# Fewer convolution taps beside the first units, and the first head's query products made in two halves of the tokens

### Which function is being tuned?

```python
def conformer_conv(h, w_pw1, b_pw1, w_dw, b_dw, ln_g, ln_b, w_pw2, b_pw2):
    a, gate = jnp.split(h @ w_pw1 + b_pw1, 2, axis=-1)
    y = a * jax.nn.sigmoid(gate)
    y = lax.conv_general_dilated(y, w_dw[:, None, :], window_strides=(1,),
                                 padding=[(CONV_K // 2, CONV_K // 2)],
                                 dimension_numbers=('NWC', 'WIO', 'NWC'),
                                 feature_group_count=CONV_W) + b_dw
    y = jax.nn.silu(layernorm(y, ln_g, ln_b))
    return y @ w_pw2 + b_pw2
...
def peer_ffn(h, w_query, sub_keys, u_emb, v_emb):
...
    def one_chunk(ci):
        hc = lax.dynamic_slice_in_dim(h, ci * T_CHUNK, T_CHUNK, axis=1)
        q = (hc @ w_query).reshape(B, T_CHUNK, PEER_HEADS, 2, PEER_DKEY // 2)
        s = jnp.einsum('bthpd,hpnd->bthpn', q, sub_keys).astype(jnp.float32)
        s_top, i_top = lax.top_k(s, PEER_TOPK)
        cand = (s_top[..., 0, :, None] + s_top[..., 1, None, :]).reshape(B, T_CHUNK, PEER_HEADS, PEER_TOPK * PEER_TOPK)
        cand_idx = (i_top[..., 0, :, None] * PEER_NKEYS + i_top[..., 1, None, :]).reshape(cand.shape)
        g_s, pos = lax.top_k(cand, PEER_TOPK)
        e_idx = jnp.take_along_axis(cand_idx, pos, axis=-1)
        g = jax.nn.softmax(g_s, axis=-1)
        u = u_emb[e_idx]
        act = jax.nn.gelu(jnp.einsum('btd,bthkd->bthk', hc, u).astype(jnp.float32), approximate=False)
        return jnp.einsum('bthk,bthkd->btd', (g * act).astype(h.dtype), v_emb[e_idx])
```

### Which lines change?

Convolution: while the first units run, VectorE makes two taps beside a unit (four from the seventh on), and splits a weight unit one earlier, between two taps. Once two slices are finished, the last three run in turn rather than two. The means over the channels take the last two VectorE slices last. ScalarE loads its root table and splits the next weight unit before it empties the last tap results.

Last layer: the products of the first two query units are made for the first 128 tokens (with a column for the shift), then for the other 128; the first head's scores of the first half come directly behind the first. VectorE makes the first half's queries ahead of the normed tokens, four normed half slices, the first eight picks, then the other normed slices and the second half's queries, and then goes on with the routing. Query units 2 to 5 wait for all normed tokens, and the scores of the second half.

```diff
@@ -220,6 +220,7 @@
         raw_bank = [ps[4], ps[5]]
         xa = {n: HID[:, at:at + 2064].rearrange("p (k t) -> p k t", k=8)
               for n, at in (("mlp0", 2048), ("conv", 5104), ("mlp1", 2048), ("b2", 2048), ("ffn", 2048))}
+        xa_first = [HID[:, 2048 + 258 * k:2308 + 258 * k].rearrange("p (n t) -> p n t", n=2)[:, :, 0:128] for k in range(8)]
         a_of = {"mlp0": 1, "conv": 2, "mlp1": 3, "b2": 3, "ffn": 5}
         shifts = {n: sh[:, 2 * k:2 * k + 2] for k, n in enumerate(FIRST)}
 
@@ -247,6 +248,8 @@
                 row_tiles += new
             if (name, b, u) == ("w_in", 0, 3):
                 row_tiles += [("gmix", 0), ("gmix", 1)]
+            if name == "wq" and (b, u) == (0, 0):
+                dense_names += [("wq", 0, d, 0, "first tokens") for d in range(2)]
             dense_names += new
             used.append(new[-1])
         row_at = {name: i for i, name in enumerate(row_tiles)}
@@ -352,7 +355,7 @@
         xa_done = Steps(sem("act_x_scaled"), [(n, k) for n in FIRST for k in range(8)])
         shifted = Steps(sem("dve_shift_share"), [(n, d) for n in FIRST for d in range(2)])
         s_sig, s_sum = sem("act_first_gate"), sem("dve_last_squares")
-        hp_done = Steps(sem("dve_h_by_root"), range(8))
+        hp_done = Steps(sem("dve_h_by_root"), [(n, k) for n in range(2) for k in range(8)])
         s_rt, s_rtd, s_pq = sem("pe_root_turned"), sem("dve_rstd_of_tokens"), sem("dve_first_queries")
         n_sc = Steps(sem("dve_scaled"), [(n, k) for n in hs for k in range(8)])
         n_hi = Steps(sem("act_h_hi"), [(n, k) for n in hs for k in range(8)])
@@ -574,12 +577,14 @@
                     shift_columns(n, M[:, layer, 24 * half:24 * half + 8])
 
             def shift_columns(n, b):
-                affined.then_inc(ve.tensor_copy(xa[n][:, :, 256:258], b.unsqueeze(2).broadcast_to([128, 8, 2])), (n, "b"))
+                c = slice(128, 130) if n == "ffn" else slice(256, 258)
+                affined.then_inc(ve.tensor_copy(xa[n][:, :, c], b.unsqueeze(2).broadcast_to([128, 8, 2])), (n, "b"))
 
             def shift_share(n, d, bias=None):
 
-                V.wait_ge(*dense[raw_names(n)[d]])
-                s_, p = shifts[n][:, d:d + 1], raw_bank[d][:, 256:257]
+                V.wait_ge(*dense[("wq", 0, d, 0, "first tokens") if n == "ffn" else raw_names(n)[d]])
+                at = 128 if n == "ffn" else 256
+                s_, p = shifts[n][:, d:d + 1], raw_bank[d][:, at:at + 1]
                 shifted.then_inc(ve.tensor_copy(s_, p) if bias is None else ve.tensor_tensor(s_, p, bias, ALU.add), (n, d))
 
             def norm(n, a, b, r, start=0, end=10):
@@ -939,16 +944,19 @@
 
             chains, begun, given = [], set(), set()
 
+            def running():
+                return {kt for kt, _ in chains}
+
             def pump(n):
                 for _ in range(n):
                     for kt in CV:
-                        if len(chains) < 2 and kt not in begun and kt in given:
+                        if len(chains) < (3 if len(begun - running()) > 1 else 2) and kt not in begun and kt in given:
                             begun.add(kt)
-                            chains.append(taps(kt))
+                            chains.append((kt, taps(kt)))
                     if not chains:
                         return
                     c = chains.pop(0)
-                    if next(c):
+                    if next(c[1]):
                         chains.append(c)
 
             for s in range(4):
@@ -964,15 +972,15 @@
                                                                    op0=ALU.add, op1=ALU.mult), name)
                         given.add(kt)
                     unit(first["pw1", s] + u)
-                    if (s, u) == (0, 1):
-                        pump(2)
-                        ahead(raw_at["conv"] + 3)
-                        pump(2)
-                    else:
-                        pump(4)
+                    j = 4 * s + u
+                    pump(1 if j < 7 else 2)
+                    if j:
+                        ahead(first["pw1", 0] + min(15, j + (2 if j < 3 else 1)))
+                    pump(1 if j < 7 else 2)
             pump(200)
             V.wait_ge(s_mean, 1)
             V.wait_ge(*y_v[CV[-1]])
+            V.wait_ge(*y_v[CV[-2]])
             for kt in range(8):
                 ve.tensor_tensor(yc[:, kt, :], yc[:, kt, :], ps[7][:, 0:256], ALU.subtract).then_inc(s_cen, 1)
             for kt in range(8):
@@ -1138,24 +1146,33 @@
                 ve.tensor_tensor(s8[:, 0, :], s8[:, 0, :], s8[:, kt, :], ALU.add).then_inc(s_sum, 1)
             V.wait_ge(*r_root["ffn"])
             root = rr[:, norms.index("ffn") % 2, :]
-            for kt in range(8):
-                V.wait_ge(*xa_done["ffn", kt])
-                hp_done.then_inc(ve.scalar_tensor_tensor(out=hp[:, kt, :], in0=root, scalar=M[:, 2, 24 + kt:25 + kt],
-                                                         in1=xa["ffn"][:, kt, 0:256], op0=ALU.mult, op1=ALU.add), kt)
-            V.wait_ge(s_rt, 1)
-            ve.reciprocal(rt[:], ps[1][:, 0:4]).then_inc(s_rtd, 1)
-            for n in range(2):
+
+            def first_queries(n):
                 c = slice(128 * n, 128 * n + 128)
                 for d, name in enumerate(raw_names("ffn")):
                     if n == 0:
                         shift_share("ffn", d)
                         V.wait_ge(*shifted["ffn", d])
+                    elif d == 0:
+                        V.wait_ge(*dense[raw_names("ffn")[1]])
                     ins = ve.scalar_tensor_tensor(out=pq[:, d, c], in0=root[:, c], scalar=shifts["ffn"][:, d:d + 1],
-                                                  in1=raw_bank[d][:, c], op0=ALU.mult, op1=ALU.add)
+                                                  in1=(ps[0][:, 128 * d:128 * d + 128] if n else raw_bank[d][:, 0:128]), op0=ALU.mult, op1=ALU.add)
                     if n:
                         out_v.then_inc(ins, name)
                     else:
                         ins.then_inc(s_pq, 1)
+
+            def h_by_root(n, kts):
+                c = slice(128 * n, 128 * n + 128)
+                for kt in kts:
+                    V.wait_ge(*xa_done["ffn", kt])
+                    hp_done.then_inc(ve.scalar_tensor_tensor(out=hp[:, kt, c], in0=root[:, c], scalar=M[:, 2, 24 + kt:25 + kt],
+                                                             in1=xa_first[kt][:, n, :], op0=ALU.mult, op1=ALU.add), (n, kt))
+
+            first_queries(0)
+            V.wait_ge(s_rt, 1)
+            ve.reciprocal(rt[:], ps[1][:, 0:4]).then_inc(s_rtd, 1)
+            h_by_root(0, range(4))
 
 
             def best16(vals, idx, src, work):
@@ -1332,7 +1349,11 @@
 
             route = route_steps()
             V.wait_ge(s_const, 5)
-            for i in range(5):
+            next(route)
+            h_by_root(0, range(4, 8))
+            h_by_root(1, range(8))
+            first_queries(1)
+            for i in range(4):
                 next(route)
             for l in range(128):
                 dot(l)
@@ -1373,8 +1394,10 @@
             def scaled(n, kt):
 
                 S.wait_ge(*affined[n, "c" if n == "mlp0" and kt > 5 else "b"])
-                xa_done.then_inc(se.activation(xa[n][:, kt, 0:256], xT[:, kt, :], ACT.Copy,
-                                               scale=ab[:, a_of[n], kt:kt + 1]), (n, kt))
+                dst, src = xa[n][:, kt, 0:256], xT[:, kt, :]
+                if n == "ffn":
+                    dst, src = xa_first[kt], src.rearrange("p (n t) -> p n t", n=2)
+                xa_done.then_inc(se.activation(dst, src, ACT.Copy, scale=ab[:, a_of[n], kt:kt + 1]), (n, kt))
 
             def squares(n, kts):
 
@@ -1618,6 +1641,9 @@
                                                      bias=col["bpw1"][:, 8 + kt:9 + kt]), name)
             S.wait_ge(s_const, 4)
             for d in range(len(TAPS) + 8):
+                if d == len(TAPS):
+                    sqrt_next()
+                    ahead(first["pw2", 0])
                 if d >= 8:
                     S.wait_ge(s_tap, d - 7)
                 if d < len(TAPS):
@@ -1627,8 +1653,6 @@
                     kt = conv_emptied[d]
                     y_a.then_inc(se.activation(yc[:, kt, :], ps[4 + CP.index(kt)][:, 0:256], ACT.Identity,
                                                bias=col["bdw"][:, kt:kt + 1]), kt)
-            sqrt_next()
-            ahead(first["pw2", 0])
             for kt in range(8):
                 square("ln", kt)
             root("ln")
@@ -1846,6 +1870,7 @@
             G.wait_ge(s_mod, NM)
             gather(0)
             gather(1)
+            G.wait_ge(*out_v[raw_names("ffn")[1]])
             gather(2)
             for l in range(3, 128):
                 if l == 4:
@@ -1918,11 +1943,33 @@
                         if kt == 7:
                             dense.then_inc(mm, name)
 
+            def first_pair(n, kts):
```

(48 more changed lines are left out.)

### What did one profiled run look like?

One profiled execution on the slowest core, in us unless ns is written; L12 is line 12 of the kernel. 1 busy time (PEld: TensorE's weight loads), 2 busy tenths in 40 slices (PEclk: granted clock), 3 DMA queues, 4 the chain that ended last, 5 costly groups with the idle time before them and its releaser, 6 DMA issues.

```text
span 1520.7 us, 20247 instructions
## 1 busy us (share of the span) xinstructions
PE 1374.4 (90%) x7310; PEld 1006.7 (66%) x7310; DVE 1188.6 (78%) x2402; ACT 720.7 (47%) x1636; POOL 341.6 (22%) x312
## 2 busy tenths in 40 slices
PE   8999999999999999999999999998787687877776
PEld 3878899999897999999888855444332232322222
DVE  6977888887998689897787787778877777767645
ACT  4555565456476755556354444333433343333322
POOL 1100100001000100003001354444644354434440
PEclk9999999999999999999999999999999899999999
DMA  9764369998530489994433699999999999999995
GB/s 388 316 243 161 144 224 357 361 351 312 208 126 1 167 330 369 349 343 160 167 111 139 238 422 422 420 422 421 420 422 421 422 421 421 422 422 421 422 421 243
DMA packets 66341, 477.12 MB, mean 314 GB/s; under 512 B 7361, under 2 KB 7361, under 8 KB 9153
## 3 DMA queue, kind: packets, MB, share of 16 engines
q0 software_dynamic: 36864, 268.45, 42.5%
q1 hardware_dynamic: 29376, 207.37, 36.5%
q10 hardware_dynamic: 2, 0.01, 0.0%
HBM read 474.75 MB, written 1.05 MB: 313 GB/s over the span
## 4 chain that ended last, share of the span: by engine, by line
PE 52%; DMA 30%; DVE 10%; ACT 4%; issue 2%; POOL 1%; ACTq 0%; DVEq 0%; POOLq 0%
DMA ring<-in_uv,crow 11%; DMA row_x<-in_uv,crow 9%; PE ps L2344 7%; PE ps L1896 5%; PE ps L1897 5%; PE ps L1898 5%; DMA HID<-in_uv,crow 5%; PE ps L2213 3%; DMA ring<-in_um 3%; PE ps L2216 3%; PE ps L2215 3%; PE ps L2240 3%; PE ps L2357 2%; DVE WB L537 2%; PE ps L1929 2%
## 5 line engine op out<-in xcount | busy, mean ns | idle before, releaser
L537 DVE TENSOR_TENSOR WB<-ring,WB 128x1024 fp32r<-128x1024 f32 x208 | 256.0, 1233 | 46.7 <-ACT WB L1366 44.6
L1366 ACT ACTIVATE WB<-ring 128x1024 fp32r<-128x1024 f32 x208 | 218.5, 1052 | 120.4 <-PE ps L2216 87.0
L1896 PE MATMUL ps<-hH,WB 128*128 128x256 f32 x752 | 216.1, 287 | 5.3 <-DVE WB L537 3.3
L2344 PE MATMUL ps<-ring,P 128*128 128x512 f32 x376 | 175.1, 611 | 46.0 <-ACT P L1727 46.0
L1898 PE MATMUL ps<-hH,WB 128*128 128x256 f32 x752 | 213.4, 284 | 0.0
L1897 PE MATMUL ps<-hL,WB 128*128 128x256 f32 x752 | 213.3, 284 | 0.0
L1717 ACT ACTIVATE On<-On 128x2 f32<-128x2 f32 x126 | 25.6, 203 | 358.7 <-DVE On L1282 358.6
L522 DVE CUSTOM_DVE_ANT_0 ring<-ring,crow,cols 128x1024 f32<-128x1024 f32 x128 | 163.7, 1281 | 20.0 <-DMA ring<-in_um 19.8
L2344 PEld LDWEIGHTS ps<-ring,P 128*128 128x128 f32 x376 | 69.7, 193 | 149.3 <-ACT P L1727 77.2
L1282 DVE CUSTOM_DVE_ANT_0 ring<-ring,cT 128x1024 f32<-128x1024 f32 x94 | 114.5, 1225 | 62.9 <-DMA ring<-in_uv,crow 62.2
L1896 PEld LDWEIGHTS ps<-hH,WB 128*128 128x128 f32 x752 | 144.7, 192 | 7.9 <-DVE WB L537 4.3
(11 more groups left out here) (353 smaller groups left out, 2899.1 us busy)
## 6 DMA issues: line engine op xcount, KB each, us to landing
ring<-in_stream SPq DMA_DIRECT2D x112, 1024.0 KB, 6.1
ring<-in_um SPq DMA_DIRECT2D x66, 1024.0 KB, 7.5
ring<-in_wm SPq DMA_DIRECT2D x4, 1024.0 KB, 12.8
bias<-in_bias SPq DMA_DIRECT2D x2, 2048.0 KB, 15.4
HID<-in_um SPq DMA_DIRECT2D x4, 512.0 KB, 18.3
row_h<-in_stream SPq DMA_DIRECT2D x2, 1024.0 KB, 8.0
ring<-in_uv,crow POOLq DMA_INDIRECT x94, 27.5
xT<-in_xT SPq DMA_DIRECT2D x1, 1024.0 KB, 8.9
```

Source lines behind the costliest of these rows:

```text
L537: ve.tensor_tensor(unit_dst(j, 1), unit_src(j), f(unit_dst(j, 0)), ALU.subtract).then_inc(s_lo, 1)
L1366: se.activation(unit_dst(j, 0), unit_src(j), ACT.Copy).then_inc(s_hi, 1)
L1896: te.matmul(o, wh[:, c], hi[:, kt, :], start=(kt == 0), stop=False)
L2344: mm = te.matmul(ps[4 + 2 * n + q][:, :], diag[:, g % 8, :], row_ap[row_of[g]][:, 1024 + q * 512:1536 + q * 512], start=(g % 128 == 0), st ...
```

### How long did it take before?

| | us |
|---|---|
| time, median of three runs (lowest, highest) | 1522.09 (1521.91, 1522.61) |
| the profiled execution's own time | 1522.05 |
| its span | 1520.7 |
| TensorE busy | 1374.4 (90%) |
| VectorE busy | 1188.6 (78%) |
| ScalarE busy | 720.7 (47%) |
| GpSimd busy | 341.6 (22%) |

### What did the forecast say?

The prediction took VectorE's taps to end the convolution and the gather transfers to run to the end in the last layer. With 4.0 us off and 2.0 us on, it gave 1520.1 us, range 1516.6 to 1522.3 us.

### Faster or slower?

The kernel needs nearly the same time, 0.42% more.

| | before | after |
|---|---|---|
| time, median of six runs (us) | 1522.01 | 1528.63 |
| lowest, highest (us) | 1520.96, 1522.61 | 1526.61, 1530.26 |
| ratio to before, 95% interval | | 1.0042 [1.0031, 1.0053] |
| span of the profiled execution (us) | 1520.7 | 1526.1 |
| the profiled execution's own time (us) | 1522.05 | 1527.39 |

The change made the kernel slower by 0.42%, some 6.4 us (6.6 us between the medians). Both parts lose. Times of profile lines are counted from the start of each kernel's own span.

A forecast was written before the change was run, and what follows sets the result against it.

The forecast's parts named there:

- The convolution gives 4.0 us.: Convolution: VectorE's last taps close the stage; cheaper taps, early lone taps and ScalarE's moved work together take 4.0 us off.
- the early pause of 2.9 us: Convolution, early: TensorE stands still 2.9 us behind a late split; splitting earlier frees nearly 5 us there but pays little.
- ScalarE's load and split: Convolution: ScalarE's table load and weight split leave the way of the squares, about 0.7 us.
- A tap costs 0.47 us where one slice ends alone.: Convolution, VectorE: last 38 taps 0.47 us each, 0.40 where two slices alternate; three ending together take 2.8 us off.
- The first gather starts 3.4 us earlier.: Last layer: first scores no longer wait for eight normed slices and all 256 tokens' products; gather about 3.4 us earlier.
- Query unit 2 comes 5.5 us later, TensorE's clock may cost 1 to 2 us more, and the transfers run dry.: Last layer: query unit 2 waits for first picks, remaining normed slices and second-half scores, delaying buffers and first refill.
- the slack of 4.7 us: Last layer: delay that the buffers of query units 2 to 5 and the first refill were assumed to have available.
- About 2 us lost there.: Last layer: the later buffers eat the first gather's earlier start and lose about 2 us more.
- It ends slower if the three-slice turn frees nothing and the gathers cost 5 us.: Whole kernel, the slower case: three-slice turn frees nothing, starved gathers cost 5 us, 1525.5 us; chance of slower 0.08.

### Why was the prediction wrong?

The forecast was 1520.1 us with a range of 1516.6 to 1522.3 us, no clear change; the kernel took 1528.63 us, slower by 0.42% [0.31%, 0.53%].

The main cause is the convolution, by TensorE's order. The change lets VectorE turn its last three slices together, so slice 2 is finished late, beside slices 3 and 4; but TensorE's mean product of slice 2 still stood between the taps of TensorE's own last slice. TensorE waited 6.12 us there with taps behind it that could have run, had only a granted clock of 0.50 (1.2 of 2.4 GHz) afterwards, and the stage became 3.49 us longer. With that one product moved behind all taps and everything else of the change kept, the kernel took 1521.93 us, 6.7 us less: level with before, as the stage then gave back about what the last layer lost. The second cause is that layer, where the reordering starved the gathers. Each part alone made the kernel slower by about as much, the convolution's to 1525.20 us and the last layer's to 1525.04 us, against 1521.43; it is the convolution that was forecast as a gain.

- "The convolution gives 4.0 us." This step failed. Its parts were sized well: taps at 0.40 us each to the end (34.12 us for 86), the early pause of 2.9 us gone, ScalarE's load and split out of the squares' way. With the mean product moved, the stage became 4.04 us shorter, and the convolution's part alone took 1518.10 us against 1521.89. What the step left out is that turning slices together does not only end the last one earlier, it ends the first of them later, and that an engine's program consumed that one in a fixed place. It treated VectorE's last tap as the stage's end and didn't walk TensorE's list of means against the new finishing times: the last tap did end earlier, at 472.25 us (474.55 before), but the means were taken off only from 480.59 us (475.46 before). The distance from the stage as forecast (-4.0 us) to the stage as measured (+3.49 us) is 7.5 us; the whole was missed by 8.5 us. The Trainium skill's page "PSUM — Partial Sum Buffer", section "Engine vs sequencer instructions", states that matrix products start and complete in program order. The trace agrees: no tap was made in the 6.12 us in front of slice 2's product.
- "A tap costs 0.47 us where one slice ends alone." This was a mean over 38 taps, of which the first ones still alternated with another slice's; the last 17 taps before started 0.52 us apart. The sum of 38 x 0.40 us isn't touched by it.
- "The first gather starts 3.4 us earlier." Right: 3.43 us, counted from the layer's beginning.
- "Query unit 2 comes 5.5 us later, TensorE's clock may cost 1 to 2 us more, and the transfers run dry." Right in kind, and the reason held: with the last layer's part alone, but the normed slices and the second half's queries made ahead of the picks, the transfers stayed full and the kernel took 1521.62 us, level with before. In the kernel after, query unit 2 started 5.88 us later, the clock cost 0.94 us more, and the first refill came 6.84 us later. Set against the slack of 4.7 us that the forecast took, that leaves 2.1 us; the span from the layer's beginning to the end grew by 2.27 us in the profiled execution. The forecast gave no row for that slack and no run measured it by itself; these two numbers would make it about 4.6 us.
- "About 2 us lost there." Too small. The last layer's part alone took 1525.04 us, 0.29% [0.16%, 0.43%] over before, 2.4 to 6.5 us. In the profiled executions of the three kernels that have this order (the kernel after, the last layer's part alone, and the whole change with slice 2's mean product moved) the stretch from the layer's beginning to the end grew by 2.3, 2.8 and 3.4 us; for the first two these executions took less than their kernels' medians (1527.39 against 1528.63, 1523.52 against 1525.04). One source of the spread is in view: the two query units behind TensorE's pauses took 8.01, 8.48 and 9.63 us, against 7.07 us at the full clock. The rest of the difference to the medians stays open.
- "It ends slower if the three-slice turn frees nothing and the gathers cost 5 us." The side, which the forecast gave a chance of 0.08, came true, and so did the starved gathers (3.6 us by medians). The other half of the mechanism did not: the turn did free VectorE's time, and the convolution's loss was a wait in another engine, TensorE.

### What carries over to other kernels?

When a change makes several results finish together, list who reads each of them and at which place of its own program. The reader of the first of them may stand in the way of work that has nothing to do with it; moving that one reader, here TensorE's mean product of one slice out of eight, turned a part that cost 3.5 us into one that gives 4. And an earlier start of a long stream of transfers pays only if the buffers that it will want next come free early enough too: here the stream of gathers began 3.4 us sooner and ran dry about 24 us after that, because the same reordering had delayed the buffers' last reader by 6.8 us.

### What did the runs show of the hardware that was not expected?

Short pauses of TensorE were followed by the lower granted clock. At the start of the last layer of the kernel after there were two, of 2.13 and 2.38 us with 1.11 us of work between them. In the kernel with the last layer's part alone the clock fell already behind the first pause, of 2.13 us, during the products between the two (mean 0.70, first line), which took 1.26 us rather than 1.11. In the convolution of the kernel before, a single pause of 2.9 us was followed by a mean of 0.60 over the next 4.3 us.

What it costs differs, for the two query units that follow, between 0.9 and 2.6 us (8.01, 8.48 and 9.63 us against 7.07), and the clock accounts for all of it. The other three lines are exactly these query units, in the kernel after, with the last layer's part alone, and with the whole change but slice 2's mean product moved (us; PE, PEld, DVE, ACT, POOL busy; granted clock, DMA share, GB/s). Time by mean clock is 7.05, 7.04 and 7.03 us, so the price depends on how much of the stretch at the lower clock falls on them.

```profile
858.36:859.62 1.26, 1.26 (x4) 0.63 (x4) 1.26 (x6) 0.00 (x0) 1.01 (x1) 0.70 0.87 221
867.26:875.27 8.01, 8.01 (x33) 6.58 (x32) 7.19 (x26) 0.86 (x2) 4.16 (x5) 0.88 0.99 413
862.84:871.32 8.48, 8.48 (x33) 6.92 (x32) 7.11 (x26) 0.86 (x2) 4.16 (x5) 0.83 1.01 418
860.66:870.29 9.63, 9.63 (x33) 7.69 (x32) 7.19 (x26) 0.86 (x2) 4.16 (x5) 0.73 1.00 415
```
